# A state-space branch that recurs once per four tokens, in a two-layer hybrid decoder trunk

## What was changed

The recurrence is rewritten so that it steps once per four tokens. With powers of the transition, four inputs are brought into one step's state at once; the outputs of the four tokens come from the state before the step and, by a block product, from the four inputs themselves, the skip included.
- `su` is made token-major: the four tokens of a step are four row sets of 128 steps, `u` (every fourth column) is the stationary operand and the two `su` chunks side by side are the moving one. 16 transposes (`turn_u`) bring it to channels times four tokens.
- DVE builds the weights of the way in (`s5_in_weights`) and out (`s5_out_weights`) from powers of the transition; 32 transposes (`turn_in_w`) turn the first; 32 short products (`kernels`) make the block, to which DVE adds the skip and which ACT places (`place_w`, 16 copies).
- What ran 16 times over 512 tokens runs four times (q) over four pairs of 128 steps each: `s5_in`, `s5_front`, `s5_scan`, `s5_back`, `s5_out`, gelu, and a transpose back (`turn_y`). POOL makes only the phases (`turns`), and zeroes the weight buffers; the additions and the splits of all side chunks are DVE's.
- The split of `gq` has buffers of its own and is done inside the boundary (ACT and DVE); `ga` goes behind `gs`; the split of `glu1` starts after `gs3`; SP waits for the last `s5_out` before it loads `w_alpha`.

The diff, cut to its core (allocations, signals and helpers left out):

```diff
@@ PE
+            for kt in range(KT - 1):
+                pe.wait_ge(u_ready.sem, u_ready.of(q, kt + 1))
+                for t in range(S5_T):
+                    dst = bank[t][:, :].rearrange("p (s n) -> p s n", s=2)
+                    pe.matmul(dst, u_hi[:, kt, t::S5_T], wh[:, :, kt, :], start=kt == 0, stop=False)
+                    pe.matmul(dst, u_hi[:, kt, t::S5_T], wl[:, :, kt, :], start=False, stop=False)
+                    pe.matmul(dst, u_lo[:, kt, t::S5_T], wh[:, :, kt, :], start=False, stop=False)
...
+            def kernels(L):
+                pe.wait_ge(ct_ready.sem, ct_ready.of(L, 1))
+                pe.wait_ge(c_placed.sem, c_placed.of(L, 4))
+                pe.wait_ge(wt_kept.sem, wt_kept.of(L, 7))
...
+            def s5_in(L, q):
...
+                for part in range(2):
+                    for i in range(4):
+                        m = pe.matmul(bank[4 + part][:, i * P:(i + 1) * P], s5_wt[:, q, part, i * P:(i + 1) * P],
+                                      s5_u[:, q, i * P:(i + 1) * P], start=True, stop=True)
+            def s5_out(L, q):
...
+                for i in range(4):
...
+                    pe.matmul(dst, s5_u[:, q, i * P:(i + 1) * P], s5_w[:, j, :], start=True, stop=False)
+                    for part in range(2):
+                        m = pe.matmul(dst, s5_x[:, part, i, :], s5_ct[:, part, j, 1:].rearrange("p t g n -> p (t g n)"),
+                                      start=False, stop=part == 1)
...
+                turn_c(L)
+                steps = {1: ((turn_u, 0), (turn_u, 1)), 2: ((turn_u, 2), (turn_u, 3)), 3: ((turn_in_w, 0), (turn_in_w, 1)),
+                         4: ((turn_in_w, 2), (turn_in_w, 3)), 8: ((s5_in, 1),), 9: ((s5_out, 0),), 10: ((s5_in, 2), (turn_y, 0)),
+                         12: ((s5_in, 3), (s5_out, 1)), 13: ((turn_y, 1),), 14: ((s5_out, 2),), 15: ((turn_y, 2),),
+                         17: ((s5_out, 3),), 18: ((turn_y, 3),)}
+                for n, (name, k) in enumerate(SIDE):
+                    (value_tile if name[:2] == "gv" else chunk_tile)(L, name, k)
+                    for step, q in steps.get(n + 1, ()):
+                        step(L, q)
+                    if n + 1 == 6:
+                        kernels(L)
+                        s5_in(L, 0)
@@ ACT, between the roots of the boundary and modulate
+                    if q % 3 == 0:
+                        split_gq(q // 3)
@@ DVE
+                split_gq(L)
+                s5_powers(L)
+                s5_bbar(L)
+                split_chunk(L, "gk")
+                s5_in_weights(L)
+                split_chunk(L, "gv0")
+                s5_out_weights(L)
+                split_chunk(L, "gv1")
+                s5_front(L, 0)
+                s5_skip(L)
+                split_chunk(L, "gr0")
+                s5_scan(L, 0)
+                s5_back(L, 0)
...
@@ POOL
+                pool.memset(s5_in_w[:, :, :, :, :, :].rearrange("p a j t g h -> p (a j t g h)"), 0.0).then_inc(s5_zeroed.sem, 1)
+                pool.memset(s5_ct[:, :, :, :, :, :].rearrange("p a j t g h -> p (a j t g h)"), 0.0).then_inc(s5_zeroed.sem, 1)
...
+                for q in range(4):
+                    turns(L, q)
```

More of the change, by code:

```diff
@@ L103 @@
 TILES, EMPTIED, READY_BEFORE_FFN2 = mixer_tiles()
[L105 to L110, removed]
+SIDE = [(name, k) for name, n, _ in MIXER[2:13] for k in range(n)]
+S5_T, S5_STEPS = 4, SEQ // 4
+NEXT_SPLIT = {2: "gv0", 4: "gv1", 6: "gr0", 8: "gr1", 10: "gs0", 12: "gs1", 14: "gs2", 16: "gs3", 18: "ga", 20: "glu1"}
 DIFF_BLOCKS = DIFF_HEADS * TB
@@ L252, in build @@
[L252 to L256, removed]
+        s5_b = shared("s5_b", 16, [P, 2, S5_PAIRS, S5_CH])
+        s5_t = shared("s5_t", 18, [P, 2, S5_PAIRS, S5_CH])
+        s5_cd = shared("s5_cd", 20, [P, 2, 4, 2, 64])
+        s5_c = shared("s5_c", 100, [P, 2, S5_PAIRS, S5_CH])
+        s5_m = [shared(f"s5_m{i}", 24 + 4 * i, [P, S5_T, S5_PAIRS, S5_CH]) for i in range(2)]
@@ L770, in first_chunks @@
                 q = 3 * L + 1
[L771 to L787, removed]
+                first, second = (chunk_of(L, f"su{i}") % 2 for i in range(2))
@@ new lines, in first_chunks @@
+                pe.wait_ge(u_ready.sem, u_ready.of(q, KT))
+                for s in (first, second):
+                    for t in range(S5_T):
+                        m = matmul3(bank[t][:, 256 * s:256 * s + 256], u_hi[:, KT - 1, t::S5_T], u_lo[:, KT - 1, t::S5_T],
+                                    wh[:, s, KT - 1, :], wl[:, s, KT - 1, :], False, s == second)
+                        if s == second and t < S5_T - 1:
+                            m.then_inc(tile_ready.sem, 1)
+                    m.then_inc(chunk_done[s].sem, 1)
@@ L824, in s5_in @@
[L824 to L828, removed]
-                else:
[L830 to L833, removed]
+                        m = pe.transpose(bank[6 + i][:, q * P:(q + 1) * P], s5_cd[:, i, q].rearrange("p a n -> p (a n)"), ident[:, :])
@@ new lines, in kernels @@
+            def kernels(L):
[4 more added lines that the diff above has]
+                    for part in range(2):
+                        for i in range(4):
+                            j = 4 * q + i
+                            m = pe.matmul(bank[6][32 * i:32 * i + 32, q * P:(q + 1) * P],
+                                          s5_in_w[:, part, j, 0].rearrange("p g h -> p (g h)"),
+                                          s5_ct[:, part, j, 0:S5_T].rearrange("p t g n -> p (t g n)"), start=part == 0, stop=part == 1)
+                m.then_inc(k_ready.sem, 1)
@@ L834, in s5_in @@
+            def s5_in(L, q):
+                if q == 0:
+                    pe.wait_ge(wt_kept.sem, wt_kept.of(L, 8))
+                else:
+                    pe.wait_ge(front_done.sem, front_done.of(L, q))
                 for part in range(2):
[L835 removed]
+                    for i in range(4):
+                        m = pe.matmul(bank[4 + part][:, i * P:(i + 1) * P], s5_wt[:, q, part, i * P:(i + 1) * P],
+                                      s5_u[:, q, i * P:(i + 1) * P], start=True, stop=True)
@@ L836, in s5_in @@
                 m.then_inc(bu_ready.sem, 1)
[L838 to L847, removed]
+            def s5_out(L, q):
+                if q == 0:
+                    pe.wait_ge(w_placed.sem, w_placed.of(L, 16))
+                else:
+                    pe.wait_ge(gelu_done.sem, gelu_done.of(L, q))
+                pe.wait_ge(back_done.sem, back_done.of(L, q + 1))
+                for i in range(4):
+                    dst = bank[6][:, i * P:(i + 1) * P]
+                    j = 4 * q + i
+                    pe.matmul(dst, s5_u[:, q, i * P:(i + 1) * P], s5_w[:, j, :], start=True, stop=False)
+                    for part in range(2):
+                        m = pe.matmul(dst, s5_x[:, part, i, :], s5_ct[:, part, j, 1:].rearrange("p t g n -> p (t g n)"),
+                                      start=False, stop=part == 1)
+                m.then_inc(out_ready.sem, 1)
@@ L850, in gla_alpha, with turn_y @@
+            def turn_y(L, q):
+                pe.wait_ge(gelu_done.sem, gelu_done.of(L, q + 1))
+                if q:
+                    pe.wait_ge(split_lo.sem, split_lo.of(L, YG + q))
+                else:
+                    pe.wait_ge(wt_kept.sem, wt_kept.of(L, 8))
+                for t in range(S5_T):
+                    m = pe.transpose(bank[7][:, t * P:(t + 1) * P], s5_gel[:, t, :], ident[:, :])
+                m.then_inc(y_turned.sem, 1)
             def gla_alpha(L):
@@ L956, in mixer @@
                 first_chunks(L)
[L957 to L970, removed]
-                s5_out(L, S5_PAIRS - 2)
-                s5_out(L, S5_PAIRS - 1)
+                turn_c(L)
[10 more added lines that the diff above has]
+                        s5_in(L, 0)
                 for name in ("glu1", "glu0"):
@@ new lines, in s5_bbar, with times_powers @@
+                st.wait(back=1)
+                st.did(v.tensor_tensor(b[:, 1], b[:, 1], t[:, 1], ADD))
+                v.wait_ge(vector_steps, st.n)
+                v.sem_inc(b_ready.sem, 1)
+            def times_powers(dst, x, y, powers, n, products):
+                for part in range(2):
+                    shape = [P, n, S5_PAIRS, S5_CH]
+                    p, r = (powers[:, i, 0:n].unsqueeze(3).to_broadcast(shape) for i in (part, 1 - part))
+                    a, b = (m[:, 0:n] for m in s5_m)
+                    st.wait()
+                    st.did(v.tensor_tensor(a, x.unsqueeze(1).to_broadcast(shape), p, MUL))
+                    st.did(v.tensor_tensor(b, y.unsqueeze(1).to_broadcast(shape), r, MUL))
+                    st.wait()
+                    for g in range(2):
+                        rows = slice(64 * g, 64 * g + 64)
+                        st.did(v.tensor_tensor(dst(rows, part, g), a[rows], b[rows], products[part]))
@@ new lines, in s5_back, with states @@
+            def s5_back(L, q):
+                r = [s5_rot[:, i, :] for i in range(4)]
```

(22 more changed lines are left out.)

517 lines of the change are left out of this document (324 added, 193 removed).

## The program it belongs to

```python
# u: (tokens, 32 groups, 16 channels), 64 complex states per group
bu = einsum('lgh,gph->lgp', u, bbar)           # bbar: complex, from b, lambda and the step
x_t = abar * x_(t-1) + bu_t                    # over all 512 tokens
y = einsum('gnp,lgp->lgn', c_re, x_re) - einsum('gnp,lgp->lgn', c_im, x_im)
y = gelu(y + d_skip * u)
z = y @ w_glu + b_glu
out = z[:, :512] * sigmoid(z[:, 512:])
```

## The kernel as it stood

| | |
|---|---|
| three runs | 3020.0, 3023.16, 3029.22 us; median 3023.16 |
| the profiled execution | 3022.57 us, its span 3020.6 us |
| PE busy | 2834.1 us, 94% of the span |
| DVE, ACT, POOL busy | 1541.7, 1044.9, 536.6 us |
| granted TensorE clock, mean | 0.936 |

### Profiler output for the unedited kernel

The page is one execution under the profiler, slowest core; times in us unless marked ns, Lnnn a source line. Parts: engine busy times, 40 slices in busy tenths (PEclk is TensorE's granted clock), DMA queues, the critical chain, the costliest instruction groups (busy, mean ns, idle before and its releaser), DMA issues.

```text
span 3020.6 us, 34288 instructions
## 1 busy us (share of the span) xinstructions
PE 2834.1 (94%) x12635; PEld 2242.2 (74%) x12635; DVE 1541.7 (51%) x2235; ACT 1044.9 (35%) x1220; POOL 536.6 (18%) x251
## 2 busy tenths in 40 slices
PE   8999999888988898999999999998899889899998
PEld 7788886545776677888878888755478667788887
DVE  4777226994424437733267742578732544443322
ACT  1333224243325333343143331333342443243412
POOL 0000003644311231000010000155532223200000
PEclk6999999989988998999999999988899899899998
DMA  5665222112231124522247622211121412242321
GB/s 179 217 214 181 98 84 60 56 42 70 84 72 54 56 84 153 181 95 94 94 131 239 210 96 97 67 57 49 56 71 57 84 56 77 77 139 89 100 94 51
DMA packets 268422, 306.93 MB, mean 102 GB/s; under 512 B 17783, under 2 KB 245499, under 8 KB 268324
## 3 DMA queue, kind: packets, MB, share of 16 engines
q1 hardware_dynamic: 268172, 305.23, 32.0%
q10 hardware_dynamic: 152, 0.35, 0.0%
HBM read 303.44 MB, written 2.45 MB: 101 GB/s over the span
## 4 chain that ended last, share of the span: by engine, by line
PE 76%; DVE 12%; POOL 6%; issue 2%; ACT 2%; SPq 0%; DMA 0%; POOLq 0%; ACTq 0%; DVEq 0%
PE bank L582 22%; PE bank L583 21%; PE bank L584 21%; DVE rot L1850 2%; POOL rot L2144 1%; POOL rot L2143 1%; PE bank L596 1%; PE bank L1064 1%; POOL rot L2151 1%; DVE rot L1851 1%; POOL rot L2152 1%; PE bank L692 1%; PE bank L951 1%; ACT w_hi L1114 1%; DVE rot L1854 1%
## 5 line engine op out<-in xcount | busy, mean ns | idle before, releaser
L582 PE MATMUL bank<-u_hi,w_hi 128*128 128x512 f32 x2128 | 856.6, 403 | 33.7 <-POOL w_lo L2118 11.2
L583 PE MATMUL bank<-u_lo,w_hi 128*128 128x512 f32 x2128 | 842.6, 396 | 0.0
L584 PE MATMUL bank<-u_hi,w_lo 128*128 128x512 f32 x2128 | 841.0, 395 | 0.0
L1473 DVE TENSOR_TENSOR w_lo<-raw,w_hi 128x2048 fp32r<-128x2048 f32 x143 | 327.8, 2292 | 606.2 <-ACT w_hi L1114 606.2
L1114 ACT ACTIVATE w_hi<-raw 128x2048 fp32r<-128x2048 f32 (+1 forms) x205 | 389.6, 1901 | 675.0 <-PE bank L584 675.0
L582 PEld LDWEIGHTS bank<-u_hi,w_hi 128*128 128x128 f32 x2128 | 409.0, 192 | 163.6 <-issue 47.7
L584 PEld LDWEIGHTS bank<-u_hi,w_lo 128*128 128x128 f32 x2128 | 408.0, 192 | 87.9
L583 PEld LDWEIGHTS bank<-u_lo,w_hi 128*128 128x128 f32 x2128 | 409.4, 192 | 82.7
L2118 POOL TENSOR_TENSOR w_lo<-raw,w_hi 128x2048 fp32r<-128x2048 f32 x62 | 287.7, 4640 | 719.6 <-ACT w_hi L1114 719.6
L582 PE MATMUL bank<-g_hi,w_hi 128*128 (+1 forms) x704 | 276.2, 392 | 0.0
L584 PE MATMUL bank<-g_hi,w_lo 128*128 (+1 forms) x704 | 274.0, 389 | 0.0
(11 more groups left out here) (304 smaller groups left out, 3572.8 us busy)
## 6 DMA issues: line engine op xcount, KB each, us to landing
raw<-in_ffn_w_up SPq DMA_DIRECT2D x88, 1024.0 KB, 5.1
ada_w<-in_w_ada SPq DMA_DIRECT2D x64, 1024.0 KB, 5.1
raw<-in_w_in SPq DMA_DIRECT2D x52, 1024.0 KB, 5.2
raw<-in_ffn_w_down SPq DMA_DIRECT2D x44, 1024.0 KB, 4.9
raw<-in_w_branch SPq DMA_DIRECT2D x12, 1024.0 KB, 5.1
first_ada_w<-in_w_ada SPq DMA_DIRECT2D x8, 1024.0 KB, 12.0
raw<-in_w_out SPq DMA_DIRECT2D x8, 1024.0 KB, 4.9
raw<-in_s_w_glu SPq DMA_DIRECT2D x4, 1024.0 KB, 5.0
```

What stands on the lines that cost most here:

```text
L582: pe.matmul(dst, hi, rhi, start=first, stop=False)
L583: pe.matmul(dst, hi, rlo, start=False, stop=False)
L584: return pe.matmul(dst, lo, rhi, start=False, stop=last)
L1473: v.tensor_tensor(w_lo[s][:, :], raw[s][:, :], w_hi[s][:, :].bitcast(F32), SUB).then_inc(lo_split[s].sem, 1)
```

## A guess before measuring

PE's pace was taken as the bound, with S5 waits and low clock on top. Layer terms summed to 193.6 and 192.6 us, saving 148.1 of 3022.6: 2874 us, range 2859 to 2920.

## Timing with the edit

The kernel now needs 5.3% less time.

The changed kernel takes 2864.8 us in the median (four runs, 2855.2 to 2865.7), the kernel before 3023.0: a ratio of 0.947 (95% interval 0.946 to 0.949), 158 us less. The prediction was 2874 with a range of 2859 to 2920. The profiled execution took 2865.7 us, 156.9 less than the 3022.6 of the one before.

What follows compares the result with a forecast made beforehand.

Steps and rivals of the forecast that it cites:

- The stage: First su projection pass to last of `glu1`, late start included: 193.6 and 192.6 us, against 265.5 and 268.8 before.
- the 112 us: Per layer, what the old stage spent on S5's own passes, waits and low clock, beyond projections and tiles.
- Short float32 products: PE's 224 passes of 128 columns in `kernels`, `s5_in`, `s5_out`: 0.115 us each, 25.8 a layer.
- the row of eight: Earlier profile row of eight short products, 1.04 us, from which 0.115 us each was taken.
- Rival 2a: Short products in the S5 stage cost 0.21 us each, 21.3 us more a layer, 2917; chance 0.05.
- First projection: 84 passes of 512 columns and 24 of 256, strided loads hidden, 2.3 for low-clock start: 24.2 us.
- Rival 2b: Strided weight loads of the su projection show, adding 20.5 us a layer, 2915; chance 0.04.
- spacings of 0.2 or more: Sign in PE's rows that short products or passes with strided loads are dear.
- Transposes and seams: PE's 72 transposes, 7.8 us, and 35 changes between unlike work at 0.12, 4.2 us a layer.
- Late start: At the boundary, `gq`'s high-part copy delays the first `u_hi` and PE by 3.4 and 2.4 us; memsets priced at nothing.
- glu1: Stage's end: PE waits 1.8 us for the split after `gs3`, then 48 passes take 10.9 us.
- Cover: Other engines' work hides behind PE's list of about 165 us; thinnest margin 4 us, `s5_out_weights` before `kernels`.

## Looking back

### Why the prediction was right, and where it was off

- *The stage.* Predicted 193.6 and 192.6 us with the late start in them, measured 187.8 and 186.9 (183.5 + 4.3, 184.7 + 2.2). The mechanism held: PE's list at full clock, with no wait but the one at `glu1`. Half of what the stretch gained is the chain's waiting and the low clock, half PE's own list and the waits that stay, as the run without the chain shows; the prediction hadn't split the 112 us. That the sum came within 6 us a layer is in part luck, since the terms' errors partly cancel: in layer 1 the short products were 6.5 too dear and transposes with seams 3.1, the first projection 2.9 too cheap and the start 0.9.
- *Short float32 products*, 25.8 predicted: 1.9 for `kernels`, 17.4 for `s5_in` and `s5_out`, 19.3 together. The term that was mis-sized is `kernels`: the row of eight uses the whole width of the array, these use a quarter each and run four at a time (the run with strips one after another). That is 5.5 of the 5.8 us by which a layer was over-priced. Rival 2a (0.21 each) didn't occur.
- *First projection*, 24.2 predicted, 27.1 and 28.1 measured. The step that takes the load as hidden beside a pass of 0.226 and adds nothing for the stride failed for the 24 passes of 256 columns: with the strided loads they come 0.233 us apart, which a pass of 0.2267 all but hides (0.2345) and one of 0.12 doesn't. 84 x 0.008 + 24 x 0.113 = 3.4 us. Rival 2b named the mechanism, and its sign, spacings of 0.2 or more, showed in these 24 passes; its price of 20.5 supposed no hiding at all. The Trainium skill, "SBUF — State Buffer", "Door 1: The DMA port swizzle", says such a read pays; the rows agree, and show how much stays hidden.
- *Transposes and seams*, 12.0 predicted: 72 transposes took 7.1, and the seams come to 1.8.
- *Late start*, 3.4 and 2.4 predicted, 4.3 and 2.2 measured, 2.8 in the mean over the traces. Only one of two causes was priced. The memset, for which nothing was taken because `u_hi` waits for `gq` anyhow, is a delay of 3.3 us; that reason held, `gq`'s copy covers it nearly whole. The 0.9 more in layer 1 is `gq`'s load, whose copy started 6.4 us after the issue and not 5.5. By rows, the memset held a `TENSOR_SCALAR` (3.52 us instead of 0.17) but not the two-input operations on the same four columns just before (0.16 at 465.07, as in the kernel before), nor those beside the next memset (0.68 at 476.20). The Trainium skill, "SBUF — State Buffer", "Who interferes with whom", draws that line: a scalar operation may use a mode of two ports, which a memset blocks, while operations with two inputs mind only POOL's reads.
- *glu1*, 1.8 us predicted, 1.85 measured by the distance of the passes (the wait's own row has 1.7); 10.9 for its passes, as predicted.
- *Cover.* A margin of 4 us was given for `s5_out_weights` before `kernels`; it was 6.5 (535.3 to 541.85), though DVE took 15.0 us for it beside POOL's phases instead of the 9.2 of the sum. PE came later there by the start (0.9) and the projection (2.9), which makes up for 3.8 of the 5.8; why the margin grew all the same isn't shown. DVE's busy time in the stretch is 112 us, where the list had 86, and 23 stand beside the first projection.
- *The total.* 5.8 and 5.7 us more than predicted in the stage, 11.5, less 2.5 lost behind layer 1's `gla_alpha`: 148.1 + 11.5 - 2.5 = 157.1, the 156.9 of the profiles.

### What to carry over

Where a chain of handovers leaves gaps in PE's list, price two things apart: the list itself and the gaps with the clock behind them; here they were worth about the same, and a gap of 3 us cost 5. When a start comes late, look for two causes that end together before pricing one: removing either of these gave no more than the 1 us by which the start varies, removing both some 3 us a layer. And keep a stationary operand's stride under passes long enough to hide its load, and let products that use a strip of the array come in turn over the strips.

### What the runs showed of the hardware

- Products on 32 columns in four strips in turn: 0.029 us each; in one strip: 0.092.
- A load of 128 by 128 at a stride of four elements lasts 0.31 to 0.33 us instead of 0.19 to 0.20, and passes of 256 columns behind such loads come 0.233 us apart instead of 0.12.
- The stage from `gla_alpha` to the next sums of squares, the same in all these kernels, took 330.1 to 334.7 us in layer 1 and 327.8 to 335.4 in layer 2 over thirteen traces. In the changed kernel's layer 1 it was 333.3, before 330.8, with the same waits of PE; the passes that took longer are those of a stretch at a lower clock:

```profile
760.00:830.00 70.00, 61.77 (x327) 53.33 (x325) 16.78 (x33) 19.85 (x30) 13.69 (x3) 0.78 0.35 61
```

The kernel before had 0.85 in the same 70 us of work:

```profile
837.50:907.50 70.00, 61.77 (x350) 52.68 (x349) 18.02 (x37) 21.61 (x32) 13.71 (x3) 0.85 0.38 70
```

Why the clock steps down there at other times wasn't tested; the stage's length varies by up to 4 us either way, with no edit in it.
